# A hybrid decoder layer on 8 cores: the order of GpSimd's work in a slot, and the place of the row stores

**Profile.** How to read it: one execution, slowest core, us unless ns; L and a number is a source line. 1 busy time by engine, 2 the same in 40 slices (tenths; PEclk the granted TensorE clock), 3 DMA queues, 4 the chain that set the end, 5 groups by cost and what they waited for, 6 DMA issues and landing times.

```text
span 685.1 us, 14103 instructions; the slowest of 8 cores (678.9 to 685.1 us)
## 1 busy us (share of the span) xinstructions
PE 608.3 (89%) x4180; PEld 304.5 (44%) x4180; DVE 527.0 (77%) x1428; ACT 342.5 (50%) x558; POOL 344.1 (50%) x228
## 2 busy tenths in 40 slices
PE   0158998999989999999989899999999999999973
PEld 0124454444445445554454444454545554555431
DVE  1011887498979988999977489887988998899987
ACT  0022357655446644555575446665645664554541
POOL 4010341258685556555664065553644564456644
PEclk9999999999999999999999899999999999999996
DMA  8999999936579344327438854842533232323322
GB/s 152 201 182 174 219 183 207 287 106 163 158 176 150 97 118 85 76 79 243 151 102 260 270 177 121 223 95 73 220 81 89 86 107 64 86 85 86 104 59 108
DMA packets 68546, 97.68 MB, mean 143 GB/s; under 512 B 44056, under 2 KB 50392, under 8 KB 66040
## 3 DMA queue, kind: packets, MB, share of 16 engines
q1 hardware_dynamic: 61480, 81.58, 42.2%
q0 software_dynamic: 6992, 15.21, 14.8%
HBM read 79.99 MB, written 24.38 MB: 152 GB/s over the span
## 4 chain that ended last, share of the span: by engine, by line
PE 58%; DVE 16%; issue 8%; DMA 7%; ACT 5%; POOL 3%; DVEq 1%; POOLq 0%; another core or an unknown queue 0%; SPq 0%; ACTq 0%
PE ps L368 27%; PE ps L431 10%; PE ps L389 7%; DMA wsb_q<-w_q 6%; PE ps L411 4%; PE ps L463 2%; PE ps L419 2%; DVE rc L1159 2%; ACT hT L825 1%; DVE Sst L1297 1%; DVE scr L1140 1%; DVE rA L1121 1%; DVE scr L1189 1%; DVE Eb L1219 1%; POOL ot L1450 1%
## 5 line engine op out<-in xcount | busy, mean ns | idle before, releaser
L431 PE MATMUL ps<-wog,mixT 128*128 128x512 bf16 x528 | 122.8, 386 | 2.9 <-ACT mixT L897 1.5
L1450 POOL TENSOR_TENSOR ot<-ot,lnw_bc 128x1024 f32<-128x1024 f32 x30 | 71.4, 2382 | 90.9 <-ACT ot L884 79.4
L431 PEld LDWEIGHTS ps<-wog,mixT 128*128 128x128 bf16 x528 | 52.0, 99 | 66.9 <-issue 8.1
L1470 POOL TENSOR_TENSOR qkr<-rA,rB 128x1024 bf16<-128x1024 f32 x29 | 73.2, 2525 | 14.8 <-DVE rB L1129 11.1
L1452 POOL TENSOR_TENSOR ot<-ot,lnb_bc 128x1024 f32<-128x1024 f32 x30 | 71.2, 2374 | 4.6 <-DVE scr L1150 0.4
L1458 POOL TENSOR_TENSOR scr<-scr,smalls_s 128x1 f32<-128x1 f32 x33 | 21.1, 639 | 101.5 <-DVE scr L1195 101.5
L876 ACT ACTIVATE mixed<-rc,scr 128x128 bf16<-128x128 f32 x116 | 37.1, 390 | 64.9 <-POOL scr L1464 64.9
L389 PE MATMUL ps<-hT,wsb_q 128*128 128x512 bf16 x224 | 54.6, 392 | 3.8 <-DMA wsb_q<-w_q 2.6
L368 PE MATMUL ps<-wsb_vr,hT 128*128 128x512 bf16 x232 | 56.8, 389 | 1.1 <-DVE Sst L1297 1.1
L368 PE MATMUL ps<-wsb_ga,hT 128*128 128x512 bf16 x232 | 55.0, 380 | 0.5 <-DVE ot L1174 0.4
L368 PE MATMUL ps<-wsb_qr,hT 128*128 128x512 bf16 x232 | 55.1, 380 | 0.0
(11 more groups left out here) (203 smaller groups left out, 1204.0 us busy)
## 6 DMA issues: line engine op xcount, KB each, us to landing
xT_s<-xT SPq DMA_DIRECT2D x8, 2048.0 KB, 11.3
xt<-xp SPq DMA_DIRECT2D x32, 512.0 KB, 4.3
yp<-ot SPq DMA_DIRECT2D x29, 512.0 KB, 2.9
tabt<-tabs SPq DMA_DIRECT2D x29, 128.0 KB, 4.1
wog<-wada POOLq DMA_DIRECT2D x3, 1024.0 KB, 23.5
sld<-wada POOLq DMA_DIRECT2D x2, 1024.0 KB, 44.0
sld<-srT SPq DMA_DIRECT2D x8, 256.0 KB, 5.6
xT_s<-srT SPq DMA_DIRECT2D x8, 256.0 KB, 5.4
```

Source lines behind the costliest of these rows:

```text
L431: ins = e.matmul(bank(bk + nh), mixT[:, u % 2, kc, :], wog[:, kc, nh * 512:(nh + 1) * 512], start=kc == 0, stop=kc == 7)
L1450: e.tensor_tensor(o, o, lnw_bc[:], ALU.mult).then_inc(p_lnw, 1)
L1470: e.tensor_tensor(qkr(u).rearrange("p h d -> p (h d)"), rA[:], rB[:], ALU.add).then_inc(p_qk, 1)
```

**Timings so far.**

| what | value |
|---|---|
| median of 3 runs | 688.15 us (687.99 to 688.48) |
| profiled execution, its own time | 686.68 us |
| span of its slowest core | 685.1 us |
| TensorE busy | 608.3 us, 89% |
| VectorE busy | 527.0 us, 77% |
| ScalarE busy | 342.5 us, 50% |
| GpSimd busy | 344.1 us, 50% |
| chain that ended last | TensorE 58%, VectorE 16%, issue 8%, DMA 7%, ScalarE 5%, GpSimd 3% |

**Reference program.**

```python
h = x * (1.0 + scale) + shift
q_a, k_a, v_a, g_a, q_r, k_r, v_r, g_r = split(h @ w_in)
o_a = window_attention(q_a, k_a, v_a, sinks)
q_r, k_r = rotary(q_r), rotary(k_r) * HEAD_DIM_R ** -0.5
o_r, S = retention(q_r, k_r, v_r, S)            # intra + inter; S decays by head
o_r = (o_r - mu) * rsqrt(var + GN_EPS) * gn_w   # GroupNorm by head
mixed = concat(o_a * silu(g_a), o_r * silu(g_r))
r = ALPHA * x + gate * (mixed @ w_out)
y = (r - mean(r)) * rsqrt(var(r) + LN_EPS) * ln_w + ln_b
```

**Modification.** In the ordinary slots from unit 6 on, the weight and the bias of the output rows become two functions. GpSimd's order becomes power, weight, head sums, key decay, bias, row power, and its wait for VectorE's limit on the scores goes. In the sync engine's queue the store of unit u-2 follows the turn of unit u instead of preceding it.

```diff
     def pool_program(e):
-        def affine_bias(u):
+        def weigh_rows(u):
             o = o_rows(u)
             e.wait_ge(a_on, at(u))
             if u == 0:
                 e.wait_ge(d_ln, 32)
             e.tensor_tensor(o, o, lnw_bc[:], ALU.mult).then_inc(p_lnw, 1)
+
+        def bias_rows(u):
+            o = o_rows(u)
             e.wait_ge(p_lnw, at(u))
             e.tensor_tensor(o, o, lnb_bc[:], ALU.add).then_inc(p_yout, 1)
+
+        def affine_bias(u):
+            weigh_rows(u)
+            bias_rows(u)
...
             elif live:
-                if u == U - 1:
-                    group_rstd(u)
-                e.wait_ge(v_Ec, prompts(u))
-                affine_bias(u - 2)
-                if u < U - 1:
-                    group_rstd(u)
+                group_rstd(u)
+                weigh_rows(u - 2)
                 if nxt:
                     rotate_add(u + 1)
                     decay_keys(u + 1)
+                bias_rows(u - 2)
                 row_rstd(u - 1)
...
-            elif u > EARLY:
+            elif u == SM or u >= U - 1:
                 store_y(u - 2)
             if live and u != SM and u < U - 1:
                 turn_mixed(u)
+                if u > EARLY + 1:
+                    store_y(u - 2)
```

**Estimate beforehand.** TensorE was taken as the bound, with only some 5.3 us of idle time in three windows open to gain. Gains of 1.5 + 1.5 + 1.0 = 4.0 us, less 0.6 us for other waits, gave 684.7 us, range 682.2 to 688.0.

**Effect.** New time over old: 1.0065, so slower.

The changed kernel takes 692.40 us (median of 6 runs, 690.76 to 694.41) against 688.32 us. The ratio is 1.0065 with a 95% interval of 1.0049 to 1.0080: it is slower by 4.1 us. The forecast was 684.7 us.

A forecast was written before the change was run, and what follows sets the result against it.

The forecast's parts named there:

- Only three windows with some 5.3 us of idle TensorE: Windows at 184, 337 and 433 us: TensorE idle for 2.15, 1.36 and 1.75 us in some order; elsewhere only slack.
- The GroupNorm power first: GpSimd's power ahead of weight and bias passes: 4.0 us back in three windows, less 0.6 us for other waits.
- From 184 to 200 us: Window at 184: rotated sum about 2.3 us earlier behind only power and weight; 1.5 of 2.15 us back.
- From 433 to 449 us: Window at 433: the same cause as at 337, one slot before; 1 us back.
- From 337 to 357 us: Window at 337: power some 2.3 us earlier, copy of turned heads at about 350.4 instead of 351.91; 1.5 us back.
- The late bias and its late store: Bias ends some 7 us later, store follows the turn; row buffer next written some 6 us after store lands: no cost.
- The way to the other side: Late bias beside VectorE's residual slows VectorE 0.2 us in each of 25 slots: 5 us added, about 690 us; slower 0.07.

**Why the prediction was wrong.**

The main cause: the change puts GpSimd's bias pass, 2.35 us long and reading SBUF, where VectorE's residual starts (the sum of the scaled input rows and the output projection), an instruction with two SBUF operands. The residual stands still until the pass ends. It took up to 3.35 us instead of 1.22 in eleven slots, and TensorE waited for what VectorE does behind it. With nothing altered but a wait that puts the bias behind the residual, the kernel took 684.25 us instead of 692.40.

- **Only three windows with some 5.3 us of idle TensorE are open to a gain.** Right as a bound, though not quite as a reading: TensorE was also busy for only 24.01 of 27.00 us from 373 to 400 us, in the slot of the decode samples, whose order on GpSimd the change leaves as it was. With that wait the gain on the kernel before was 3.6 us (684.25 against 687.89, runs of one chip), and with the bias pass cut into four instructions instead 4.6 us (683.27).
- **The GroupNorm power first gives back 4.0 us in three stretches, 3.4 after a deduction.** The direction was right, the sizes were not. From 184 to 200 us, where 1.5 us were counted, 2.4 came back (24.0 to 21.6 us from one rotated sum to the next, unit 7). From 433 to 449 us 1.6 came back and not 1.0 (17.4 to 15.8, unit 20). From 337 to 357 us it was 0.7 and not 1.5: with the wait that keeps bias and residual apart, the gate activations on either side are 17.6 us apart on every core instead of 18.3. These add up to 4.7, other ordinary slots moved both ways by up to 0.9, and the whole gain of 3.6 us lay near the forecast 3.4 by chance. A part of the mechanism was missed: in 23 slots of the kernel before, GpSimd's weight pass also held VectorE's variance, the input of the power, for up to 0.98 us instead of 0.16 (0.77 in the slot of the stretch from 433 us). The new order ends that, and VectorE is busy with it for 10.0 us less in all. What this alone is worth wasn't measured.
- **The late bias and its late store cost nothing.** This step failed, and it decided the sign: the term was put at nothing, and it cost about 8.15 us (692.40 against 684.25). The argument followed the data only: who needs the stored rows, and when their buffer is free. For the store it held. Moved alone in the kernel before, it changed nothing (ratio 0.9999, interval 0.9981 to 1.0017). Put back ahead of the turn in the changed kernel, it cost 7.8 us more (700.18 us). But for the pass itself the question was what else runs in the same 2.35 us, and no data dependence tells that.
- **The way to the other side: a bias pass beside the residual slows VectorE by 0.2 us in each of 25 slots, about 690 us.** It named the right pair and came out nearest to the time, yet was given a chance of 0.07. Its size rested on the wrong model, a small slowing everywhere. What the traces show is a full stop of up to 2.1 us in eleven slots, 18.5 us in all, of which 8.15 us reached the kernel's time. That loss less the 3.6 us that the new order earns is 4.5 us; the two kernels were measured 4.1 us apart, and the difference is within what the kernel before moved between the two comparisons (688.32 and 687.89).
- **The trace of before showed it.** A GpSimd pass took 3.14 us instead of 2.35 where VectorE's residual ran beside it. The forecast made of this a slowing of 0.2 us of VectorE. It should have asked what happens when GpSimd starts first. The kernel before had that case at 169.90 us, where the residual took 3.38 us behind GpSimd's rotated sum (169.65 us, 2.54), and in the 23 variances that ended with the weight pass.

The Trainium skill has this as a rule: "SBUF — State Buffer", section "Who interferes with whom", says that a VectorE instruction with two SBUF inputs contends with a GpSimd instruction that reads SBUF, that whoever issues first keeps the shared ports for its whole instruction, and that a VectorE instruction with at most one SBUF input, outside the modes that use two ports, doesn't contend. The traces agree: 3.35 us against 1.22 with the bias first, a bias of 3.33 us against 2.35 with the residual first, and statistics of 1.29 us, unchanged beside the bias.

A part of the loss comes through TensorE's clock. Behind the longest hold TensorE was busy for 0.97 of 3.0 us, and in the next 3.7 us its granted clock was 0.61, a mean between full speed (2.4 GHz) and the lower level (1.2 GHz); eight matmuls took 3.26 us where they take 1.90 at full clock. How much of the 8.15 us is clock and how much is waiting wasn't taken apart.

Also open is what the power first is worth without the other moves; it wasn't run by itself. The collision was followed through the waits on the slowest core; the residual is long on all eight.

**What to carry to other kernels.**

Before a GpSimd pass is moved, list what VectorE runs in its new place, and look there for instructions with two SBUF operands; the timeline gives both starts, and whoever starts first holds the other for the rest of its instruction. Small instructions count too: the variance of 128x4 was held for up to 0.8 us. Put the pass beside VectorE work that reads PSUM or one SBUF operand, or cut it into short instructions: here a wait took 692.40 us to 684.25, and quarters took it to 683.27. In the changed kernel a VectorE product of a PSUM and an SBUF operand kept its 1.21 us beside the weight pass (at 315.58 us), and the pass its 2.36. When an engine is given a late piece of work, also look at what stands behind that piece in every queue that waits for it: the store ahead of the turn was free with an early bias and cost 7.8 us with a late one.

**What the runs showed of the hardware.**

- A held VectorE instruction shows as a long one, not as a wait. The residual of 3.35 us counts as busy. VectorE's busy time grew by 18.2 us in the residual and fell by 10.0 in the variance. With smaller terms the total grew by 7.5 us, and it hides most of what happened. The residual's mean rose from some 1.25 to 1.86 us although its median hardly moved (1219 to 1254 ns); minimum, median and maximum of a line show it at once.
- The hold is released between GpSimd instructions that stand back to back: with quarters of 256 columns the residual got in after the first, some 0.5 us, and the rest of the quarters waited (3.76 us for the four).
- What is left to do after the hold is nearly the whole instruction: the residual ended 1.08 us behind the bias pass and takes 1.22 alone. The variance of 0.16 us ended 0.01 to 0.03 us behind the weight pass.
- Both orders of the same pair occur in one kernel, slot by slot, and nearly the same on all cores: 10 to 12 residuals of a core are held. What looks like a penalty that comes and goes is the phase between two engines. A delay of 0.45 us in one slot turned a residual of 1.26 us into one of 3.02.
